# Reordering the input blocks of a gated convolution layer, with two of its taps moved to the matrix engine

## The chip, the cores and the metric

One core of a Trainium2 chip runs the whole program. The engines named below are TensorE (PE; its weight loads are PEld), VectorE (DVE), ScalarE (ACT), GpSimd (POOL) and SyncE (SP, which starts the DMA transfers of the weights). The metric is the device time of one execution in microseconds, the median of several runs.

## What is computed

A network of several layers on 512 positions of 1024 channels. The change touches the second half's odd layer only:

```python
def _odd_mixer(h, w_in, conv_w, conv_b, ln_g, ln_b, w_out):
    proj = jnp.einsum('bsd,de->bse', h, w_in)
    val = proj[..., :CONV_CHANNELS]
    gt = proj[..., CONV_CHANNELS:2 * CONV_CHANNELS]
    z = proj[..., 2 * CONV_CHANNELS:]
    g = (val * jax.nn.sigmoid(gt)).astype(jnp.float32)
...
    c = lax.conv_general_dilated(
        g, kern, window_strides=(1,), padding=[(CONV_KERNEL - 1, 0)],
        dimension_numbers=('NWC', 'WIO', 'NWC'), feature_group_count=CONV_CHANNELS)
    c = c + conv_b.astype(jnp.float32)
    mu = jnp.mean(c, axis=-1, keepdims=True)
...
    y = (jax.nn.silu(c) * jax.nn.silu(z.astype(jnp.float32))).astype(h.dtype)
    return jnp.einsum('bse,ed->bsd', y, w_out)
```

The convolution has 31 taps and is separate for each channel, so a tap is one product of a channel's row with one number. It runs over positions, and the layer norm behind it needs the mean over all 1024 channels.

## The kernel before

Channels lie on the 128 partitions, so the 1024 channels are 8 chunks, and a chunk of activations is a tile of 128x512. The layer's input matrix has 24 blocks of 1024x128: block by block a chunk of value, gate or z comes out in one of four PSUM banks (`lin`). Each block's weights are split into a high and a low part so that three fast products replace one exact one: ACT copies the loaded block into `wh` (`high_part`, line 357), POOL subtracts that from `raw` into `wl` (`low_part`, line 365), and PE multiplies (lines 1624 to 1626, 24 matmuls a block). There are four slots for weights. SP loads block b+4 when block b is done, and `high_part` and `low_part` of step b treat block b+3. POOL's count of low parts (`w_split`) is what PE waits for before a block.

Blocks 0 to 15 come as value, gate, value, gate, a pair for each of the 8 chunks, and blocks 16 to 23 are the 8 chunks of z. For a chunk:

- ACT (`gate_and_taps`) waits until the gate block is done, copies the value to `gpad` (line 1474), takes the sigmoid of the gate (line 1475), waits for POOL's product, and makes the products of the last 7 taps (line 1482, seven instructions into the buffers `taps`).
- POOL (`gate_and_sums`) multiplies value and sigmoid (`gated`, line 2094) and adds ACT's seven products in six dependent steps (line 2108).
- DVE makes the other 24 taps in PSUM, two chunks at a time with their steps in turn (lines 1521 and 1525), and adds POOL's sum (line 1529).

The order on each engine is the order of the code: each engine runs its instructions in turn, and a wait holds all that is behind it. On POOL a chunk is two low parts, the gating product, and then at once the six sums. On ACT it is two high parts, copy, sigmoid, and seven products. After the chunks come the z blocks with their Silu (line 1491). Then PE adds the 8 chunks over channels with a matrix of ones (`odd_tensor`, line 1461, which stands behind the last z block in PE's order), DVE makes the mean (line 1531) and the rest of the norm follows.

Of the kernel before, what the change touches and what calls it, by code (L numbers as in the profile page):

```python
# [8 lines left out]
ALU = mybir.AluOpType  # L9
# [3 lines left out]
P = 128  # L13
# [93 lines left out]
def build(nc, x_in, weights, vecs, consts, rel_bias, buckets, w_gates, pool_w, bst, cst, scratch, turn, out):  # L107
    ctx = ExitStack()
    with ctx:
        def sem(name):  # L110
            return ctx.enter_context(nc.semaphore(name))
# [73 lines left out]
        def region(start, n):  # L185
            return mix[:, start:start + n]
# [29 lines left out]
        cols_summed = sem("cols_summed")  # L216
        root_ready = sem("root_ready")
        diag_ready = sem("diag_ready")
        spread = sem("spread")
        line_out = sem("line_out")  # L220
        mask_loaded = sem("mask_loaded")
# [1230 lines left out]
        sig_o = chunks(region(12800, KD * T))  # L1452
        mean = region(16896, T)
        tap_acc = sig_o
        taps = [region(17408 + T * j, T) for j in range(POOL_TAPS)]

        def odd_tensor(pe):

            for c in range(KD):
                pe.wait_ge(o_conv, c + 3)  # L1460
                last = pe.matmul(banks[:, 6, :], ones, cc[:, c, :], start=(c == 0), stop=(c == KD - 1))  # L1461
            last.then_inc(o_sum, 1)
            sumsq_of(pe, squares, 0)

        def odd_scalar(act):
            act.wait_ge(o_v, 1)
            def gate_and_taps(i):
                for s in range(2):
                    if s or not isinstance(i, int):
                        high_part(act, "odd.in", 2 * s, 4 * i)  # L1470
                    high_part(act, "odd.in", 2 * s + 1, 4 * i)
                    act.wait_ge(blocks_done, BLK["odd.in"] + 2 * s + 2 + 4 * i)
                    g = gpad[:, bass.ds(2 * i + s, 1), PAD:PAD + T].rearrange("p a n -> p (a n)")
                    act.activation(g, lin[2 * s], ACT.Copy)
                    act.activation(at(sig_o, 2 * i + s), lin[2 * s + 1], ACT.Sigmoid).then_inc(tiles_freed, 2)
                    act.wait_ge(g_mul, 2 * i + s + 1)
                    act.wait_ge(tap_sum, POOL_TAPS * (2 * i + s) + 1)
                    for j in range(POOL_TAPS):
                        tap = CONV_K - POOL_TAPS + j
                        g = gpad[:, bass.ds(2 * i + s, 1), tap:tap + T].rearrange("p a n -> p (a n)")  # L1480
                        w = vec[:, bass.ds(2 * CONV_K * i + (VEC["conv_w"] + CONV_K * s + tap), 1)]
                        act.activation(taps[j], g, ACT.Copy, scale=w).then_inc(tap_prod, 1)  # L1482

            gate_and_taps(0)
            with act.Fori(1, 4) as i:
                gate_and_taps(i)
            with act.Fori(0, 2) as i:
                for m in range(4):
                    high_part(act, "odd.in", m, 4 * i + 16)
                    act.wait_ge(blocks_done, BLK["odd.in"] + 17 + m + 4 * i)  # L1490
                    act.activation(at(zz, 4 * i + m), lin[m], ACT.Silu).then_inc(tiles_freed, 1)
# [12 lines left out]
        def odd_vector(dve):  # L1504
            ts, tt, stt = dve.tensor_scalar, dve.tensor_tensor, dve.scalar_tensor_tensor
            dve.memset(gpad[:, :, 0:PAD], 0.0).then_inc(o_v, 1)
            dve.memset(mean[:, 0:8], 0.0).then_inc(o_conv, 2)
            dve.wait_ge(o_v, 1)
            cw = VEC["conv_w"]
            with dve.Fori(0, 4) as i:  # L1510

                own = CONV_K - POOL_TAPS
                gs = [gpad[:, bass.ds(2 * i + s, 1), :].rearrange("p a n -> p (a n)") for s in range(2)]
                cs_ = [banks[:, 4 + s, :] for s in range(2)]
                for tap in range(own):
                    for s in range(2):
                        w = vec[:, bass.ds(2 * CONV_K * i + (cw + CONV_K * s + tap), 1)]
                        if tap == 0:
                            dve.wait_ge(g_mul, 2 * i + s + 1)
                            dve.wait_ge(o_conv, 2 * i + s + 1)  # L1520
                            ts(cs_[s], gs[s][:, 0:T], w, vec[:, bass.ds(2 * i + (VEC["conv_b"] + s), 1)],
                               ALU.mult, ALU.add).then_inc(o_v, 1)
                        else:
                            dve.wait_ge(o_v, 2 * own * i + 2 * (tap - 1) + s + 2)
                            stt(cs_[s], gs[s][:, tap:tap + T], w, cs_[s], ALU.mult, ALU.add).then_inc(o_v, 1)
                for s in range(2):
                    dve.wait_ge(o_v, 2 * own * i + 2 * (own - 1) + s + 2)
                    dve.wait_ge(tap_sum, POOL_TAPS * (2 * i + s + 1) + 1)
                    tt(at(cc, 2 * i + s), cs_[s], at(tap_acc, 2 * i + s), ALU.add).then_inc(o_conv, 1)
            dve.wait_ge(o_sum, 1)  # L1530
            ts(mean, banks[:, 6, :], 1.0 / D, None, ALU.mult).then_inc(o_cen, 1)
# [141 lines left out]
        def _(pe):  # L1673
# [105 lines left out]
            linear("odd.in", "odd")  # L1779
            odd_tensor(pe)  # L1780
            linear("odd.out", "odd.y")
            square_tensor(pe, "final")
# [263 lines left out]
        def _(pool):  # L2046
# [40 lines left out]
            even_pool(pool)  # L2087
            split_low(pool, "odd", "odd.in")

            def gated(i, s):  # L2090
                pool.wait_ge(tiles_freed, FREE0 + TILE["odd.in"] + 4 * i + 2 * s + 2)
                pool.sem_inc(pool_turn, 1)
                g = gpad[:, bass.ds(2 * i + s, 1), PAD:PAD + T].rearrange("p a n -> p (a n)")
                pool.tensor_tensor(g, g, at(sig_o, 2 * i + s), ALU.mult).then_inc(g_mul, 1)  # L2094

            def gate_and_sums(i):
                for s in range(2):
                    if s or not isinstance(i, int):
                        low_part(pool, "odd.in", 2 * s, 4 * i)
                    low_part(pool, "odd.in", 2 * s + 1, 4 * i)  # L2100
                    gated(i, s)
                    a = at(tap_acc, 2 * i + s)
                    for j in range(1, POOL_TAPS):
                        pool.wait_ge(tap_prod, POOL_TAPS * (2 * i + s) + j + 1)
                        if j > 1:
                            pool.wait_ge(tap_sum, POOL_TAPS * (2 * i + s) + j)
                        pool.sem_inc(pool_turn, 1)
                        pool.tensor_tensor(a, taps[0] if j == 1 else a, taps[j],  # L2108
                                           ALU.add).then_inc(tap_sum, 2 if j == POOL_TAPS - 1 else 1)
            gate_and_sums(0)  # L2110
            with pool.Fori(1, 4) as i:
                gate_and_sums(i)
            with pool.Fori(4, 6) as i:
                for s in range(4):
                    low_part(pool, "odd.in", s, 4 * i)
# [132 lines left out]
```

## Time and profile before

| what | value |
|---|---|
| median of 3 runs | 2794.43 us (2792.47 to 2794.62) |
| the profiled execution | 2798.81 us, of which 2797.0 us is the span of the trace |
| mean granted TensorE clock | 0.944 of full speed |
| PE busy | 93% of the span |
| POOL busy | 46% |
| ACT, DVE busy | 36%, 35% |

The span is measured from the first to the last instruction. The shares are means over the whole program; the layer that is changed takes only its last part, from about 2526 us on, and other engines set the pace there than in the rest.

### The profile page before, as it was taken

To read this page: it belongs to the slowest core of one execution; us is meant where nothing else is said; L and a number is where in the kernel's file an instruction comes from. 1 tells how busy PE (TensorE), PEld (TensorE's weight loads), DVE (VectorE), ACT (ScalarE), POOL (GpSimd) and SP (SyncE) were. 2 spreads that over 40 slices of the span, in tenths; PEclk is the share of its full clock that TensorE was granted. 3 is DMA by queue.
4 is the path that set the end of the run, shared out by engine and by line. 5 is a ranking of instruction groups with operands and counts; after the bars stand their busy time and mean duration, and the time that the engine had idled before them with its cause. 6 is when DMAs were issued, how large, how long until landed. Compare 5 with 4: busy or idle time off the path is not lost. (4 is left out here: it accounts for less than half of the span.)

```text
span 2797.0 us, 31691 instructions
## 1 busy us (share of the span) xinstructions
PE 2591.9 (93%) x11348; PEld 2081.1 (74%) x11348; DVE 983.9 (35%) x1541; ACT 1003.4 (36%) x1351; POOL 1293.9 (46%) x683
## 2 busy tenths in 40 slices
PE   7999999899999999999999799989999986988787
PEld 5888878655788888888886676778888875766656
DVE  2222330044522211422213521634224169214973
ACT  4333333266533332433332323434333332234442
POOL 4555544300455554555543333136555453246843
PEclk9999989999999999999998899889999988998888
DMA  3233433200132333232331122022333322221211
GB/s 120 97 97 111 129 98 98 83 1 1 60 105 95 94 104 105 76 97 97 98 105 68 60 83 75 1 75 83 97 97 98 105 75 76 81 75 61 67 52 61
DMA packets 69332, 228.35 MB, mean 82 GB/s; under 512 B 8803, under 2 KB 13283, under 8 KB 69132
## 3 DMA queue, kind: packets, MB, share of 16 engines
q1 hardware_dynamic: 63456, 218.63, 24.4%
q10 hardware_dynamic: 4956, 5.61, 0.7%
q0 software_dynamic: 848, 3.15, 0.3%
q8 instruction: 46, 0.75, 0.1%
q14 instruction: 26, 0.21, 0.0%
HBM read 222.75 MB, written 6.84 MB: 82 GB/s over the span
## 5 line engine op out<-in xcount | busy, mean ns | idle before, releaser
L365 POOL TENSOR_TENSOR wl_sb<-raw_sb,wh_sb 128x1024 fp32r<-128x1024 f32 x401 | 971.2, 2425 | 1102.8 <-ACT wh_sb L357 1100.4
L1624 PE MATMUL banks<-xh_sb,wh_sb 128*128 128x512 f32 x2064 | 818.7, 397 | 77.0 <-POOL wl_sb L365 60.2
L1625 PE MATMUL banks<-xh_sb,wl_sb 128*128 128x512 f32 x2064 | 813.2, 394 | 0.0
L1626 PE MATMUL banks<-xl_sb,wh_sb 128*128 128x512 f32 x2064 | 812.5, 394 | 0.0
L357 ACT ACTIVATE wh_sb<-raw_sb 128x1024 fp32r<-128x1024 f32 x401 | 423.9, 1059 | 809.2 <-DMA raw_sb<-weights 805.6
L1624 PEld LDWEIGHTS banks<-xh_sb,wh_sb 128*128 128x128 f32 x2064 | 393.8, 191 | 168.9 <-issue 57.5
L1626 PEld LDWEIGHTS banks<-xl_sb,wh_sb 128*128 128x128 f32 x2064 | 393.6, 191 | 83.6
L1625 PEld LDWEIGHTS banks<-xh_sb,wl_sb 128*128 128x128 f32 x2064 | 394.6, 191 | 81.7
L1624 PE MATMUL banks<-hh_sb,wh_sb 128*128 128x512 f32 x704 | 273.9, 389 | 0.0
L1625 PE MATMUL banks<-hh_sb,wl_sb 128*128 128x512 f32 x704 | 273.9, 389 | 0.0
L1626 PE MATMUL banks<-hl_sb,wh_sb 128*128 128x512 f32 x704 | 273.9, 389 | 0.0
L2015 DVE TENSOR_TENSOR hf_sb<-banks,rstd_sb 128x512 f32<-128x512 f32 x88 | 60.8, 691 | 383.2 <-PE banks L1626 378.0
L2053 POOL TENSOR_TENSOR hl_sb<-hf_sb,hh_sb 128x512 f32 (+1 forms) x88 | 114.3, 1299 | 128.1 <-ACT hh_sb L1852 128.1
L394 POOL TENSOR_TENSOR xl_sb<-hf_sb,xh_sb 128x512 fp32r<-128x512 f32 x80 | 106.5, 1354 | 139.2 <-ACT xh_sb L387 91.7
L1932 DVE SCALAR_TENSOR_TENSOR xs_sb<-banks,vecs_sb,x_sb 128x512 f32<-128x512 f32 x32 | 24.0, 751 | 375.8 <-ACT hf_sb L1806 375.8
L2012 DVE TENSOR_TENSOR hf_sb<-banks,rstd_sb 128x512 f32<-128x512 f32 x88 | 60.8, 691 | 268.4 <-PE banks L1626 267.2
L1624 PEld LDWEIGHTS banks<-hh_sb,wh_sb 128*128 128x128 f32 x704 | 132.1, 188 | 27.5
L1626 PEld LDWEIGHTS banks<-hl_sb,wh_sb 128*128 128x128 f32 x704 | 132.1, 188 | 27.5
L1625 PEld LDWEIGHTS banks<-hh_sb,wl_sb 128*128 128x128 f32 x704 | 132.1, 188 | 27.3
L1852 ACT ACTIVATE hh_sb<-hf_sb 128x512 f32 (+1 forms) x88 | 55.5, 631 | 254.2 <-DVE hf_sb L2018 254.1
L1683 PE MATMUL banks<-xh_sb,wh_sb 128*128 128x512 f32 x240 | 104.8, 437 | 39.1 <-issue 24.5
L2018 DVE TENSOR_TENSOR hf_sb<-hf_sb 128x512 f32<-128x512 f32 x88 | 128.4, 1459 | 13.5 <-ACT hf_sb L1848 10.7
(357 smaller groups left out, 2706.6 us busy)
## 6 DMA issues: line engine op xcount, KB each, us to landing
raw_sb<-weights SPq DMA_DIRECT2D x404, 512.0 KB, 3.5
scratch<-scratch ACTq DMA_DIRECT2D x1, 2560.0 KB, 11.7
x_sb<-x_in SPq DMA_DIRECT2D x8, 256.0 KB, 8.7
mix_sb<-scratch POOLq DMA_DIRECT2D x1, 2048.0 KB, 9.1
out<-hf_sb SPq DMA_DIRECT2D x8, 256.0 KB, 2.2
turn<-mix_sb SPq DMA_DIRECT2D x4, 256.0 KB, 3.2
mix_sb<-turn SPq DMA_DIRECT2D x4, 256.0 KB, 4.8
turn<-mix_sb ACTq DMA_DIRECT2D x4, 256.0 KB, 2.5
```

What stands on the lines that cost most here:

```text
L357: act.activation(wh[:, slot, :], raw[:, slot, :], ACT.Copy).then_inc(w_hi, 1)
L365: pool.tensor_tensor(wl[:, slot, :], raw[:, slot, :], wh_f[:, slot, :], ALU.subtract).then_inc(w_split, 1)
L394: pool.tensor_tensor(xl[:, c, :], hf[:, c, :], xh_f[:, c, :], ALU.subtract).then_inc(xn_ready, 1)
L1624: pe.matmul(dst, wh[:, q, cols], in_hi, start=first, stop=False)
L1625: pe.matmul(dst, wl[:, q, cols], in_hi, start=False, stop=False)
L1626: return pe.matmul(dst, wh[:, q, cols], in_lo, start=False, stop=last)
L1683: pe.matmul(lin[s], wh[:, s, tile], xh[:, k, :], start=(k == 0), stop=False)
L1852: act.activation(at(hh, 2 * i + s), ht[:, s, :], ACT.Copy).then_inc(h_hi, 1)
L2012: dve.tensor_tensor(sg[:, s, :], lin[2 * s], rstd[:, :], ALU.mult).then_inc(gate_scaled, 1)
L2015: dve.tensor_tensor(ht[:, s, :], lin[2 * s + 1], rstd[:, :], ALU.mult).then_inc(tiles_freed, 2)
L2018: dve.tensor_tensor(ht[:, s, :], ht[:, s, :], sg[:, s, :], ALU.mult).then_inc(h_mul, 1)
L2053: pool.tensor_tensor(at(hl, 2 * i + s), ht[:, s, :], at(hh_f, 2 * i + s), ALU.subtract).then_inc(h_lo, 1)
```

## The change

The 24 input blocks come in groups of six, one group for a pair of chunks: value, gate, value, gate, z, z. The host packs the weights in that order. ACT, POOL, PE and DVE get this stage written out, without loops. For chunks 2 to 7 PE makes the first two taps: ACT makes four diagonal matrices of 128x128 for each pair (`diagonals`), and PE multiplies two of them with `gpad` for a chunk, in fp32 (`conv_taps`). PE does that for the even chunk of a pair behind the second gate's block, and for the odd chunk behind the pair's first z block. DVE then makes 22 taps for these chunks, and 24 for chunks 0 and 1. The bias is added in the last step instead of the first. The buffers `taps` are doubled, and the six sums of a pair's odd chunk are split, three behind each z block's low part. The ones matmuls of chunks 0 to 5 wait for chunk 5.

The core of the diff:

```diff
-        taps = [region(17408 + T * j, T) for j in range(POOL_TAPS)]
+        taps = [[region(17408 + T * (POOL_TAPS * q + j), T) for j in range(POOL_TAPS)] for q in range(2)]
+        ODD = [(kind, 2 * i + s) for i in range(4) for kind, s in
+               (("v", 0), ("g", 0), ("v", 1), ("g", 1), ("z", 0), ("z", 1))]
+        PE_TAPS = 2
...
+            def conv_taps(c):
+                pe.wait_ge(g_mul, c + 1)
+                pe.wait_ge(diag_taps, c - 1)
+                if c >= 4:
+                    pe.wait_ge(o_conv, c - 1)
+                for tap in range(PE_TAPS):
+                    last = pe.matmul(conv_bank(c), tap_diag[c // 2 % 2][2 * (c % 2) + tap], gpad[:, c, tap:tap + T],
+                                     start=(tap == 0), stop=(tap == PE_TAPS - 1))
+                last.then_inc(pe_taps, 1)
...
+                block_mm(pe, lin[b % 4], b % 4, xh, xl)
+                if kind == "g" and c % 2 and c > 1:
+                    conv_taps(c - 1)
+                if kind == "z" and c % 2 == 0 and c > 1:
+                    conv_taps(c + 1)
...
             for c in range(KD):
-                pe.wait_ge(o_conv, c + 3)
-                last = pe.matmul(banks[:, 6, :], ones, cc[:, c, :], start=(c == 0), stop=(c == KD - 1))
+                pe.wait_ge(o_conv, 8 if c < 6 else c + 3)
+                last = pe.matmul(banks[:, 4, :], ones, cc[:, c, :], start=(c == 0), stop=(c == KD - 1))
...
+            for b, (kind, c) in enumerate(ODD):
+                if b:
+                    high_part(act, "odd.in", b % 4, b - b % 4)
+                if kind == "v" and c % 2 == 0 and c:
+                    diagonals(c // 2)
+                if kind == "g":
+                    act.wait_ge(blocks_done, BLK["odd.in"] + b + 1)
+                    act.activation(gpad[:, c, PAD:PAD + T], lin[(b - 1) % 4], ACT.Copy)
+                    act.activation(sig_o[:, c, :], lin[b % 4], ACT.Sigmoid).then_inc(tiles_freed, 2)
+                    act.wait_ge(g_mul, c + 1)
+                    if c > 1:
+                        act.wait_ge(tap_sum, POOL_TAPS * (c - 1) + 1)
                     for j in range(POOL_TAPS):
...
+                for tap in range(PE_TAPS if i else 0, own):
...
+                            if i and tap == PE_TAPS:
+                                dve.wait_ge(pe_taps, c - 1)
...
+            for b, (kind, c) in enumerate(ODD):
+                if b:
+                    low_part(pool, "odd.in", b % 4, b - b % 4)
+                if kind == "g":
+                    gated(b, c)
+                elif b > 1:
+                    pair = 2 * (b // 6)
+                    if (kind, c % 2) == ("v", 1):
+                        tap_sums(pair, range(1, POOL_TAPS))
+                    elif kind == "z":
+                        tap_sums(pair + 1, range(1, 4) if c % 2 == 0 else range(4, POOL_TAPS))
```

On POOL, at the start of the stage, the kernel before has these rows (chunks 0 and 1; `wl_sb` is a low part, line 2094 the gating product, line 2108 the sums):

```order
L394 TENSOR_TENSOR xl_sb<-hf_sb,xh_sb 128x512 x3
L365 TENSOR_TENSOR wl_sb<-raw_sb,wh_sb 128x1024
L2094 TENSOR_TENSOR mix_sb<-mix_sb 128x512
L2108 TENSOR_TENSOR mix_sb<-mix_sb 128x512 x6
L365 TENSOR_TENSOR wl_sb<-raw_sb,wh_sb 128x1024 x2
```

The changed kernel has, from the same place to the gating product of chunk 2 (low parts at line 368, the gating product at 2137, the sums at 2146):

```order
L368 TENSOR_TENSOR wl_sb<-raw_sb,wh_sb 128x1024
L2137 TENSOR_TENSOR mix_sb<-mix_sb 128x512
L368 TENSOR_TENSOR wl_sb<-raw_sb,wh_sb 128x1024
L2146 TENSOR_TENSOR mix_sb<-mix_sb 128x512 x6
L368 TENSOR_TENSOR wl_sb<-raw_sb,wh_sb 128x1024
L2137 TENSOR_TENSOR mix_sb<-mix_sb 128x512
L368 TENSOR_TENSOR wl_sb<-raw_sb,wh_sb 128x1024
L2146 TENSOR_TENSOR mix_sb<-mix_sb 128x512 x3
L368 TENSOR_TENSOR wl_sb<-raw_sb,wh_sb 128x1024
L2146 TENSOR_TENSOR mix_sb<-mix_sb 128x512 x3
L368 TENSOR_TENSOR wl_sb<-raw_sb,wh_sb 128x1024 x2
L2137 TENSOR_TENSOR mix_sb<-mix_sb 128x512
```

A low part now stands between each gating product and the sums of the same chunk.

On ACT, the kernel before has for chunk 0 and the start of chunk 1 (`wh_sb` is a high part, line 1474 the copy, 1475 the sigmoid, 1482 the tap products):

```order
L357 ACTIVATE wh_sb<-raw_sb 128x1024
L1474 ACTIVATE mix_sb<-banks 128x512
L1475 ACT_TABLE_LOAD
L1475 ACTIVATE mix_sb<-banks 128x512
L1482 ACTIVATE mix_sb<-mix_sb,vecs_sb 128x512 x7
L357 ACTIVATE wh_sb<-raw_sb 128x1024 x2
```

The changed kernel has for chunk 1, the two z blocks of the pair and the start of the next pair (line 360 the high part, 1522 the copy, 1523 the sigmoid, 1529 the products, 1533 the Silu of z, 1511 the diagonals):

```order
L1529 ACTIVATE mix_sb<-mix_sb,vecs_sb 128x512 x7
L360 ACTIVATE wh_sb<-raw_sb 128x1024
L1533 ACT_TABLE_LOAD
L1533 ACTIVATE mix_sb<-banks 128x512
L360 ACTIVATE wh_sb<-raw_sb 128x1024
L1533 ACTIVATE mix_sb<-banks 128x512
L360 ACTIVATE wh_sb<-raw_sb 128x1024
L1511 ACTIVATE hf_sb<-consts_sb,vecs_sb 128x128 x4
L360 ACTIVATE wh_sb<-raw_sb 128x1024
L1522 ACTIVATE mix_sb<-banks 128x512
L1523 ACT_TABLE_LOAD
L1523 ACTIVATE mix_sb<-banks 128x512
```

The high part that follows a gating product still stands behind that chunk's seven products, and each pair now has a table load for the sigmoid and one for the Silu.

## Rows read from the trace of the kernel before

**Rows 1.** Busy time by engine in three stretches (length first), then clock and DMA.

```profile
2564.00:2597.00 33.00, 27.30 (x102) 21.52 (x101) 32.98 (x51) 15.11 (x24) 27.09 (x18) 0.87 0.21 65
2597.00:2630.00 33.00, 26.11 (x97) 20.57 (x96) 32.99 (x51) 15.09 (x24) 27.16 (x19) 0.85 0.19 64
2672.00:2703.00 31.00, 29.58 (x122) 24.14 (x123) 23.14 (x36) 10.98 (x13) 16.61 (x8) 0.94 0.24 80
```

**Rows 2.** The chain that ended last, at the end of the stage: start, length, what.

```profile
2702.32 0.23 PE banks L1626
2702.54 6.88 PE banks L1461 x16
```

**Rows 3.** Timeline of POOL: start, length, instruction, idle time before it and its releaser.

```profile
2544.07 2.37 POOL L365 TENSOR_TENSOR wl_sb<-raw_sb,wh_sb 128x1024 fp32r<-128x1024 f32 x1 [10.07 <-ACT wh_sb L357]
2546.56 1.09 POOL L2094 TENSOR_TENSOR mix_sb<-mix_sb 128x512 f32<-128x512 f32 x1
...
2565.06 1.29 POOL L2108 TENSOR_TENSOR mix_sb<-mix_sb 128x512 f32<-128x512 f32 x1 [1.54 <-ACT mix_sb L1482]
2566.52 1.30 POOL L2108 TENSOR_TENSOR mix_sb<-mix_sb 128x512 f32<-128x512 f32 x1 [0.17 <-POOL mix_sb L2108]
...
2573.63 4.68 POOL L365 TENSOR_TENSOR wl_sb<-raw_sb,wh_sb 128x1024 fp32r<-128x1024 f32 x2
2578.26 1.11 POOL L2094 TENSOR_TENSOR mix_sb<-mix_sb  x1
...
2610.71 1.10 POOL L2094 TENSOR_TENSOR mix_sb<-mix_sb  x1
...
2659.30 1.28 POOL L2094 TENSOR_TENSOR mix_sb<-mix_sb  x1
```

**Rows 4.** Timeline of ACT at the first chunk.

```profile
2542.94 1.06 ACT L357 ACTIVATE wh_sb<-raw_sb 128x1024 fp32r<-128x1024 f32 x1 [16.24 <-DMA raw_sb<-weights]
2543.90 0.58 ACT L1474 ACTIVATE mix_sb<-banks 128x512 f32<-128x512 f32 x1
2544.49 1.28 ACT L1475 ACT_TABLE_LOAD   x1
2545.78 0.60 ACT L1475 ACTIVATE mix_sb<-banks 128x512 f32<-128x512 f32 x1
2547.68 4.41 ACT L1482 ACTIVATE mix_sb<-mix_sb,vecs_sb 128x512 f32<-128x512 f32 x7 [1.30 <-POOL mix_sb L2094]
2551.99 1.99 ACT L357 ACTIVATE wh_sb<-raw_sb 128x1024 fp32r<-128x1024 f32 x2
```

**Rows 5.** Timeline of DVE: first and last pair of chunks, and the mean.

```profile
2547.99 0.81 DVE L1521 TENSOR_SCALAR banks<-mix_sb,vecs_sb 128x512 f32 x1 [22.22 <-POOL mix_sb L2094]
2563.82 0.81 DVE L1521 TENSOR_SCALAR banks<-mix_sb,vecs_sb 128x512 f32 x1 [15.02 <-POOL mix_sb L2094]
...
2663.58 30.37 DVE L1525 SCALAR_TENSOR_TENSOR banks<-mix_sb,vecs_sb,banks 128x512 f32<-128x512 f32 x46
2693.86 1.28 DVE L1529 TENSOR_TENSOR mix_sb<-banks,mix_sb 128x512 f32 x2
2709.45 0.69 DVE L1531 TENSOR_SCALAR mix_sb<-banks 128x512 f32<-128x512 f32 x1 [14.30 <-PE banks L1461]
```

**Rows 6.** Timeline of PE: the block after an idle stretch.

```profile
2560.09 0.79 PE L1624 MATMUL banks<-xh_sb,wh_sb 128*128 128x512 f32 x1 [7.79 <-POOL wl_sb L365]
2560.68 0.63 PE L1625 MATMUL banks<-xh_sb,wl_sb 128*128 128x512 f32 x1
...
2565.37 0.55 PE L1624 MATMUL banks<-xh_sb,wh_sb 128*128 128x512 f32 x1
2565.76 0.40 PE L1625 MATMUL banks<-xh_sb,wl_sb 128*128 128x512 f32 x1
2565.99 0.39 PE L1626 MATMUL banks<-xl_sb,wh_sb 128*128 128x512 f32 x1
```

**Rows 7.** ACT's instruction of 128x128 by line: count, busy time, mean ns.

```profile
L680 ACT ACTIVATE mix_sb<-banks 128x128 f32<-128x128 f32 x8 | 2.2, 271 | 0.0
```

More of the change, by code:

```diff
@@ L218, in build @@
         diag_ready = sem("diag_ready")
+        diag_taps = sem("diag_taps")
+        pe_taps = sem("pe_taps")
+        o_tap = [sem(f"o_tap{i}") for i in range(2)]
         spread = sem("spread")
@@ L1454, in build, with conv_bank, conv_weight, odd_in_tensor @@
         tap_acc = sig_o
-        taps = [region(17408 + T * j, T) for j in range(POOL_TAPS)]
+        taps = [[region(17408 + T * (POOL_TAPS * q + j), T) for j in range(POOL_TAPS)] for q in range(2)]
+        tap_diag = [[hf_f[:, P * (4 * q + j):P * (4 * q + j + 1)] for j in range(4)] for q in range(2)]
+        ODD = [(kind, 2 * i + s) for i in range(4) for kind, s in
+               (("v", 0), ("g", 0), ("v", 1), ("g", 1), ("z", 0), ("z", 1))]
+        PE_TAPS = 2
+        def conv_bank(c):
+            return banks[:, 4 + c % 4, :]
+        def conv_weight(c, tap):
+            col = VEC["conv_w"] + CONV_K * c + tap
+            return vec[:, col:col + 1]
+        def odd_in_tensor(pe, first_three):
+            def conv_taps(c):
[7 more added lines that the diff above has]
+                last.then_inc(pe_taps, 1)
+            first_three("odd.in", "odd")
+            for b in range(3, len(ODD)):
+                kind, c = ODD[b]
+                pe.wait_ge(w_split, BLK["odd.in"] + b + 1)
+                if b >= 4:
+                    pe.wait_ge(tiles_freed, FREE0 + TILE["odd.in"] + b - 3)
+                block_mm(pe, lin[b % 4], b % 4, xh, xl)
[3 more added lines that the diff above has]
+                    conv_taps(c + 1)
         def odd_tensor(pe):
             for c in range(KD):
-                pe.wait_ge(o_conv, c + 3)
-                last = pe.matmul(banks[:, 6, :], ones, cc[:, c, :], start=(c == 0), stop=(c == KD - 1))
+                pe.wait_ge(o_conv, 8 if c < 6 else c + 3)
+                last = pe.matmul(banks[:, 4, :], ones, cc[:, c, :], start=(c == 0), stop=(c == KD - 1))
             last.then_inc(o_sum, 1)
@@ L1466, in odd_scalar, with diagonals @@
             act.wait_ge(o_v, 1)
-            def gate_and_taps(i):
+            act.wait_ge(xn_ready, SPLIT["odd"] + 8)
+            def diagonals(i):
+                if i >= 3:
+                    act.wait_ge(pe_taps, 2 * (i - 2))
                 for s in range(2):
[L1469 to L1477, printed above, removed]
+                    for tap in range(PE_TAPS):
+                        last = act.activation(tap_diag[i % 2][2 * s + tap], ident, ACT.Copy,
+                                              scale=conv_weight(2 * i + s, tap))
+                    last.then_inc(diag_taps, 1)
@@ L1478, in gate_and_taps @@
                     for j in range(POOL_TAPS):
                         tap = CONV_K - POOL_TAPS + j
[L1480 to L1491, printed above, removed]
+                        act.activation(taps[c % 2][j], gpad[:, c, tap:tap + T], ACT.Copy,
+                                       scale=conv_weight(c, tap)).then_inc(tap_prod, 1)
+                if kind == "z":
+                    act.wait_ge(blocks_done, BLK["odd.in"] + b + 1)
+                    act.activation(zz[:, c, :], lin[b % 4], ACT.Silu).then_inc(tiles_freed, 1)
@@ L1508, in odd_vector @@
             dve.wait_ge(o_v, 1)
[L1509 to L1515, printed above, removed]
+            own = CONV_K - POOL_TAPS
+            done = [0, 0]
+            for i in range(4):
+                for tap in range(PE_TAPS if i else 0, own):
@@ L1516, in odd_vector @@
                     for s in range(2):
-                        w = vec[:, bass.ds(2 * CONV_K * i + (cw + CONV_K * s + tap), 1)]
+                        c = 2 * i + s
+                        g, acc_, w = gpad[:, c, tap:tap + T], conv_bank(c), conv_weight(c, tap)
                         if tap == 0:
[L1519 to L1522, printed above, removed]
-                        else:
-                            dve.wait_ge(o_v, 2 * own * i + 2 * (tap - 1) + s + 2)
-                            stt(cs_[s], gs[s][:, tap:tap + T], w, cs_[s], ALU.mult, ALU.add).then_inc(o_v, 1)
@@ L1526, in odd_vector @@
-                for s in range(2):
-                    dve.wait_ge(o_v, 2 * own * i + 2 * (own - 1) + s + 2)
-                    dve.wait_ge(tap_sum, POOL_TAPS * (2 * i + s + 1) + 1)
-                    tt(at(cc, 2 * i + s), cs_[s], at(tap_acc, 2 * i + s), ALU.add).then_inc(o_conv, 1)
+                            dve.wait_ge(g_mul, c + 1)
+                            ts(acc_, g, w, None, ALU.mult).then_inc(o_tap[s], 1)
+                        else:
+                            if i and tap == PE_TAPS:
+                                dve.wait_ge(pe_taps, c - 1)
+                            if done[s]:
+                                dve.wait_ge(o_tap[s], done[s])
+                            stt(acc_, g, w, acc_, ALU.mult, ALU.add).then_inc(o_tap[s], 1)
@@ L1530, in odd_vector @@
+                        done[s] += 1
+                for s in range(2):
+                    c = 2 * i + s
+                    dve.wait_ge(o_tap[s], done[s])
+                    dve.wait_ge(tap_sum, POOL_TAPS * (c + 1) + 1)
+                    bias = VEC["conv_b"] + c
+                    stt(cc[:, c, :], conv_bank(c), vec[:, bias:bias + 1], tap_acc[:, c, :], ALU.add,
+                        ALU.add).then_inc(o_conv, 1)
             dve.wait_ge(o_sum, 1)
-            ts(mean, banks[:, 6, :], 1.0 / D, None, ALU.mult).then_inc(o_cen, 1)
+            ts(mean, banks[:, 4, :], 1.0 / D, None, ALU.mult).then_inc(o_cen, 1)
@@ L1778, in _ @@
             spread_rate(pe, EVENT["odd.pre"], diag_post, 7)
-            linear("odd.in", "odd")
+            odd_in_tensor(pe, first_three)
             odd_tensor(pe)
@@ L2088, in _ @@
             split_low(pool, "odd", "odd.in")
[L2090 to L2115, printed above, removed]
+            def gated(b, c):
+                pool.wait_ge(tiles_freed, FREE0 + TILE["odd.in"] + b + 1)
+                pool.tensor_tensor(gpad[:, c, PAD:PAD + T], gpad[:, c, PAD:PAD + T], sig_o[:, c, :],
+                                   ALU.mult).then_inc(g_mul, 1)
@@ new lines, in tap_sums @@
+            def tap_sums(c, which):
+                a = tap_acc[:, c, :]
+                for j in which:
+                    pool.wait_ge(tap_prod, POOL_TAPS * c + j + 1)
+                    if j > 1:
+                        pool.wait_ge(tap_sum, POOL_TAPS * c + j)
+                    pool.tensor_tensor(a, taps[c % 2][0] if j == 1 else a, taps[c % 2][j],
+                                       ALU.add).then_inc(tap_sum, 2 if j == POOL_TAPS - 1 else 1)
+            for b, (kind, c) in enumerate(ODD):
[9 more added lines that the diff above has]
+                        tap_sums(pair + 1, range(1, 4) if c % 2 == 0 else range(4, POOL_TAPS))
@@ L2197 @@
     w = blocks(a["odd_w_in_2"][0])
-    w8.append(pairs(w[0:8], w[8:16]))
-    w8.append(w[16:24])
+    w8.append(np.stack([w[0:8].reshape(4, 2, *w.shape[1:])[:, 0], w[8:16][0::2], w[0:8][1::2], w[8:16][1::2],
+                        w[16:24][0::2], w[16:24][1::2]], 1).reshape(-1, *w.shape[1:]))
     w8.append(blocks(a["odd_w_out_2"][0]))
```

## The prediction

> **What bounds the stage now.** I read the busy times by stretch first. In the convolution's steady part DVE is busy for 32.98 us of 33, POOL for 27.09 and PE for 27.30 at a granted clock of 0.87 [rows 1]; from 2672 to 2703 us, where the z blocks run, PE is busy for 29.58 us of 31. The reader should see two works in a row: DVE is full first, then PE. The chain that ended last shows what closes the stage: the last z block ends at 2702.54, and the eight ones matmuls, queued behind it on PE, take 6.88 us [rows 2]. DVE had finished its last chunk at 2695.14 (2693.86 + 1.28) and idles 14.30 us until the mean at 2709.45 [rows 5]. The end of the stage is thus that mean; all behind it (2797.0 - 2709.45 = 87.6 us) keeps its order. So the question is when DVE can make the mean.
>
> The POOL timeline then shows what feeds DVE. The gating products of chunks 2 and 4 start at 2578.26 and 2610.71, so a pair of chunks takes 32.45 us, hardly less than DVE's 33 [rows 3]. After a gating product POOL waits only 1.54 us, for ACT's first two tap products, then adds at once; the low parts come after the sums, and ACT has their high parts ready by then.
>
> **What the change removes.** The z blocks no longer stand at the end, and only the ones matmuls of chunks 6 and 7 are left behind DVE. DVE loses four instructions for each later pair: 46 take 30.37 us, so one is 0.66 us [rows 5], and 2.6 us go per pair. If DVE alone set the pace, this would be a gain; it is priced below as a rival.
>
> **What the new order costs POOL and ACT.** In the changed order the instruction behind each gating product on POOL is a low part, and it needs a high part that stands on ACT behind that chunk's seven products. The products in turn need the gating product. So POOL waits for all of this, once in every chunk:
>
> - from gating product to first tap product 0.03 us (2547.65 to 2547.68) [rows 3, 4];
> - seven products until the next high part starts: 2547.68 to 2551.99, 4.31 us [rows 4];
> - from a high part's start to its low part's start: 2542.94 to 2544.07, 1.13 us [rows 3, 4].
>
> Together 5.47 us. It takes the place of the 1.54 us, because the sums are no longer in front to fill it. Buffers for two chunks' taps don't help: the wait is for ACT's order, not for a free buffer.
>
> The other terms from POOL's rows: a low part is 2.32 us (two from 2573.63 to 2578.26), six sums are 8.57 us (2565.06 to 2573.63), three half of that, a gating product 1.1 to 1.28, taken as 1.2 [rows 3]. From the even chunk's gating product to the odd one's POOL has wait, low, six sums, low, gate: 5.47 + 2.32 + 8.57 + 2.32 + 1.2 = 19.88 us. From the odd one to the next pair's: wait, low, three sums, low, three sums, two lows, gate: 5.47 + 2.32 + 4.28 + 2.32 + 4.28 + 4.63 + 1.2 = 24.50 us. A pair takes 44.4 us instead of 32.45, partly because two more low parts (4.6 us) moved in from the tail, but mostly by the two waits of 5.47. Chunk 0's gating product has the same work before it as now and ends at 2547.65. Chunk 7's then ends at 2547.65 + 4 x 19.88 + 3 x 24.50 = 2700.7; in the trace of before it ended at 2660.58 (2659.30 + 1.28) [rows 3].
>
> **What lies beside.** PE now waits in order: the taps of an odd chunk stand behind the first z block and wait for the odd chunk's gating product, and the second z block and the next pair's blocks are queued behind them. The ones matmuls are 16 records in 6.88 us for eight, so one fp32 matmul of 128x512 is 0.86 us at that clock [rows 2]; two taps are 1.72, and at half the clock 3.44. After 7.79 us idle, PE starts at 1.2 GHz (a matmul every 0.43 us) and is at 2.4 GHz (every 0.23 us) only 5.3 us later [rows 6]; a block of 24 is 5.46 us then. From the odd gating product: 3.44 for the taps, 6.4 for the second z block (1.8 us of it still slow), 10.9 for the next value and gate, then copy, table load and sigmoid on ACT, 2543.90 to 2546.38, 2.48 us [rows 4]: 23.2 us. POOL reaches that gating product at 24.50 - 1.2 = 23.3. This is a tie, so I allow 1 us for the hops, twice (chunks 4 and 6): 2.0 us.
>
> The diagonals are twelve ACT instructions of 128x128; the nearest row has 0.27 us each [rows 7], so 1.1 us a pair, behind a high part that POOL needs later; I cost them at nothing. Their cover is ACT's wait for the gate block; without it they would add at most 3 x 1.1. The waits for PSUM banks (chunk c - 4 summed by DVE) are over long before, since DVE now idles between pairs.
>
> **A rule weighed.** A switch between copy and sigmoid with a load costs 1.28 us of load [rows 4], and the sigmoid starts at its end (2545.78 against 2544.49 + 1.28 = 2545.77), so nothing more is paid. The Trainium skill ("ScalarE: Activation LUTs", section "What ACT_TABLE_LOAD costs") counts about 2.66 us for every switch to a different set, a load and a drain, and its section on table sets advises doing all calls of one set together, which this change gives up. By that figure the tie would be lost by 1.4 us at chunks 4 and 6, an estimate of 2.8 us more; the row shows no drain, and I go by the row.
>
> **The sum.** Chunk 7's gating product at 2700.7 + 2.0 = 2702.7. Its taps on PE, which has idled for several us: 3.4 (1.7 at full clock). DVE then has 43 steps of 0.66 = 28.4 (chunk 6's first step is already done) and two final adds, 1.4 (two were 1.28 [rows 5]; the new form has one operand more): 2735.9. Two ones matmuls, the first 0.7 us before that, on a PE that has idled for some 15 us: 2.7 more (1.0 at full clock). The mean starts at 2738.6 instead of 2709.45: 29.2 us later, 1.0%. The profiled execution would be 2798.81 + 29.2 = 2828.0; it lies 4.4 us above the median of 2794.43, so I predict 2824 for the median.
>
> The bounds: downward, no tie (2.0), taps and ones at full clock (1.7 + 1.7), and the 0.17 us gaps between dependent sums [rows 3] gone with the loop's bookkeeping (at most 0.17 x 36 = 6): +17.8, 2812. Upward, the clock.
>
> **The rivals.**
>
> *PE sets the pace at the even gating products.* If PE stays at 1.2 GHz for all three blocks behind the taps, they take 3 x 10.2, and the path is 3.44 + 30.6 + 2.48 = 36.5 instead of 23.3 us: 13.2 more, at chunks 4 and 6, 26.4 in all, 2850. For it speaks that PE waits several us per pair; against it that PE got back to 2.4 GHz within a block in the rows [rows 6]. A part of it is likelier than the whole.
>
> *Faster: the wait is not there.* If the high part were ready when POOL comes to it, POOL's own work would set the pace: 33.4 us a pair, chunk 7 gated 7 x 5.47 + 2 = 40 us earlier, at 2662, DVE done at 2694, the mean at 2695, 14 us earlier than now: 2780. It decides where the wait falls below about 1.5 us (5.47 - 27 / 7). Against it speaks ACT's order: in the trace, too, the high parts start at 2551.99, after the seventh product [rows 4].
>
> *Faster: DVE sets the end.* DVE starts in earnest with chunk 1's gating product at 2567.5, needs 31.3 us for pair 0 (2563.82 to 2595.14) and 30.4 for each of the others: 2690, the mean at 2691: 18 us earlier, 2776. It needs POOL to gate a pair in under 31 us; its lows, gates and sums alone are 33.4.
>
> *No change.* The wait cut to about a quarter, so that 7 x 4 us of it go.
>
> **Chances.** The alternation of POOL and ACT as summed, 2812 to 2833: 0.74. PE's cold clock on top, 2833 to 2850: 0.14. Faster by one of the two: 0.08. Within 0.2% (5.6 us, about what a measurement of this kernel can tell from no change): 0.04. So slower is 0.88. The range takes the first case and the nearer half of the second.
>
> **What would show it.** POOL's gating products of a pair's even chunks 44 to 46 us apart, the low part behind each of them waiting about 5.5 us for ACT's `wh_sb`; DVE idle about 15 us before each pair, waiting for PE's taps; PE idle before each odd chunk's taps; the mean near 2738. If POOL's wait for the high part is under 2 us, the main term is wrong; if the even gating products wait for ACT's sigmoid, PE has won the tie.

## The result and the profile after

The changed kernel takes 2823.03 us (median of 4 runs, 2821.97 to 2824.1) against 2794.52 us before: a ratio of 1.0103, with a 95% interval of 1.0085 to 1.012. It is slower by 28.5 us; 2824 was predicted. The profiled execution took 2824.1 us, with a span of 2822.3 us.

POOL's timeline, to be held against [rows 3], in the second pair (chunks 2 and 3). In the new code the low part is line 368, the gating product 2137, the sums 2146:

```profile
2589.06 1.11 POOL L2137 TENSOR_TENSOR mix_sb<-mix_sb 128x512 f32<-128x512 f32 x1
2595.63 2.41 POOL L368 TENSOR_TENSOR wl_sb<-raw_sb,wh_sb 128x1024 fp32r<-128x1024 f32 x1 [5.46 <-ACT wh_sb L360]
2598.00 6.91 POOL L2146 TENSOR_TENSOR mix_sb<-mix_sb 128x512 f32<-128x512 f32 x5
...
2606.30 2.34 POOL L368 TENSOR_TENSOR wl_sb<-raw_sb,wh_sb 128x1024 fp32r<-128x1024 f32 x1
2608.59 1.26 POOL L2137 TENSOR_TENSOR mix_sb<-mix_sb 128x512 f32<-128x512 f32 x1
2615.31 2.40 POOL L368 TENSOR_TENSOR wl_sb<-raw_sb,wh_sb 128x1024 fp32r<-128x1024 f32 x1 [5.46 <-ACT wh_sb L360]
...
2628.32 4.77 POOL L368 TENSOR_TENSOR wl_sb<-raw_sb,wh_sb 128x1024 fp32r<-128x1024 f32 x2
2633.05 1.09 POOL L2137 TENSOR_TENSOR mix_sb<-mix_sb 128x512 f32<-128x512 f32 x1
...
2696.70 1.26 POOL L2137 TENSOR_TENSOR mix_sb<-mix_sb 128x512 f32<-128x512 f32 x1
```

Behind each of the eight gating products the low part has waited 5.46 or 5.47 us for ACT's `wh_sb`. From the gating product of chunk 2 to that of chunk 4 it is 43.99 us (2589.06 to 2633.05), where it was 32.45 before.

The chain of work that ended last shows the same wait from its other side, at the last pair (parts: start, length, what):

```profile
2677.16 1.06 POOL mix_sb L2137
2678.24 4.41 ACT mix_sb L1529 x7
2682.65 0.96 ACT wh_sb L360
2683.68 2.39 POOL wl_sb L368
...
2694.44 2.30 POOL wl_sb L368
2696.74 1.23 POOL mix_sb L2137
2698.01 3.80 PE banks L1478 x4
2701.83 27.16 DVE banks L1566 x42
...
2730.15 0.75 DVE mix_sb L1573
2730.95 3.79 PE banks L1498 x4
2734.77 0.70 DVE mix_sb L1576
```

It goes from POOL's gating product to ACT's seven products and high part, and back to POOL's low part. Behind chunk 7's gating product follow PE's two taps, DVE's 22 taps for each of two chunks, the last ones matmuls and the mean.

DVE's timeline, against [rows 5], and below it PE's wait at chunk 3:

```profile
2613.73 28.41 DVE L1566 SCALAR_TENSOR_TENSOR banks<-mix_sb,vecs_sb,banks 128x512 f32<-128x512 f32 x43 [14.75 <-PE banks L1478]
2642.04 1.41 DVE L1573 SCALAR_TENSOR_TENSOR mix_sb<-banks,vecs_sb,mix_sb 128x512 f32<-128x512 f32 x2
2643.36 0.75 DVE L1566 SCALAR_TENSOR_TENSOR banks<-mix_sb,vecs_sb,banks 128x512 f32<-128x512 f32 x1
2657.78 28.41 DVE L1566 SCALAR_TENSOR_TENSOR banks<-mix_sb,vecs_sb,banks 128x512 f32<-128x512 f32 x43 [13.67 <-PE banks L1478]
...
2734.77 0.69 DVE L1576 TENSOR_SCALAR mix_sb<-banks 128x512 f32<-128x512 f32 x1 [3.21 <-PE banks L1498]
```

```profile
2609.91 3.78 PE L1478 MATMUL banks<-mix_sb,hf_sb 128*128 128x512 f32 x4 [10.17 <-POOL mix_sb L2137]
2612.70 1.26 PE L1669 MATMUL banks<-xh_sb,wh_sb 128*128 128x512 f32 x1
2613.80 0.40 PE L1670 MATMUL banks<-xh_sb,wl_sb 128*128 128x512 f32 x1
```

DVE was full before; now it idles 13.7 to 14.8 us ahead of each later pair. PE waits 10.17 us for the gating product of chunk 3 (5.77 and 5.65 us at chunks 5 and 7), then makes its two taps at the low clock (3.78 us; the granted clock is 0.50 up to 2613.20). PE is named as DVE's releaser, but what ended PE's own wait is POOL's gating product, and that ends the trail where the chain has it.

Busy time by engine in two stretches, against [rows 1]:

```profile
2600.00:2615.00 15.00, 5.09 (x11) 2.77 (x12) 1.27 (x2) 5.11 (x8) 9.26 (x7) 0.66 0.11 36
2615.00:2645.00 30.00, 30.00 (x130) 24.13 (x129) 29.11 (x45) 16.84 (x25) 23.33 (x15) 1.00 0.27 88
```

PE and DVE are full for 30 us; in the 15 us before, DVE is nearly idle (1.27 us) and PE works for a third of the time (5.09 us).

From the stage's first DVE instruction, a memset, to the mean it was 2709.45 - 2525.49 = 183.96 us before, and is 2734.77 - 2522.56 = 212.21 us: 28.25 more, where the medians differ by 28.5. (The two profiled executions differ by 25.3 only, since the memset came 2.93 us earlier in the second.) Split at the gating products, the 28.25 are 1.50 up to the end of chunk 0's, 38.81 from there to the end of chunk 7's (112.93 before, 151.74 now), and 12.06 less from there to the mean (48.87 before, 36.81 now). So the shorter end that the change was made for did come; the chain of gating products cost more. Behind the mean the span is as long as it was (2797.0 - 2709.45 = 87.55; 2822.3 - 2734.77 = 87.53).

### The profile page after: what moved, and what is told of

It reads as the page before. It is cut to its first block, busy times and chain, and to the rows that moved or that the text cites. A ratio compares the mean times of both kernels' runs of the same rounds, so it can differ in the third digit from the quotient of the medians.

```text
span 2822.3 us, 31080 instructions
## 1 busy us (share of the span) xinstructions
PE 2594.8 (92%) x11372; PEld 2079.6 (74%) x11372; DVE 971.5 (34%) x1529; ACT 1011.5 (36%) x1366; POOL 1293.3 (46%) x683
## 4 chain that ended last, share of the span: by engine, by line
PE 73%; POOL 7%; issue 7%; DVE 6%; ACT 5%; DMA 2%; SPq 0%; POOLq 0%; DVEq 0%; ACTq 0%
PE banks L1669 19%; PE banks L1670 19%; PE banks L1671 19%; POOL wl_sb L368 4%; PE banks L1728 2%; POOL mix_sb L2146 2%; PE banks L1729 2%; PE banks L1733 2%; DMA raw_sb<-weights 2%; PE banks L1615 2%; ACT mix_sb L1529 1%; DVE banks L1566 1%; PE banks L813 1%; PE banks L1623 1%; PE banks L584 1%
## 5 line engine op out<-in xcount | busy, mean ns | idle before, releaser
L2063 DVE TENSOR_TENSOR hf_sb<-hf_sb 128x512 f32<-128x512 f32 x88 | 129.8, 1475 | 11.9 <-ACT hf_sb L1893 9.1
```

Source lines behind the costliest of these rows:

```text
L2063: dve.tensor_tensor(ht[:, s, :], ht[:, s, :], sg[:, s, :], ALU.mult).then_inc(h_mul, 1)
```

## Experiments

The theory is that of the prediction: POOL waits behind each gating product, because the next high part stands on ACT behind seven products which need that gating product. Its rivals: (P) PE's wait in order for the odd chunk's gating product and the low clock behind it set the pace; (L) the alternation of sigmoid and Silu does, by its table loads.

**The high part ahead of the products.**

```diff
-                if b:
+                if b and ODD[b - 1][0] != "g":
                     high_part(act, "odd.in", b % 4, b - b % 4)
...
                     act.activation(sig_o[:, c, :], lin[b % 4], ACT.Sigmoid).then_inc(tiles_freed, 2)
+                    high_part(act, "odd.in", (b + 1) % 4, b + 1 - (b + 1) % 4)
                     act.wait_ge(g_mul, c + 1)
```

> The changed kernel, with ACT's high part that follows a gating product moved ahead of the chunk's seven tap products (behind the sigmoid, before the wait for the gating product). Theory (POOL waits 5.46 us behind each gating product because the next high part stands behind ACT's products): the wait goes, POOL runs at its own work of about 33.4 us a pair instead of 44, chunk 7 is gated between 2665 and 2673 us instead of 2698, and the mean moves 27 to 35 us earlier: 2788 to 2796 us. Rival P (PE waits in order for the odd chunk's gating product, and its cold clock behind that delays the next pair's blocks): that order is untouched, so at most a few us: 2813 to 2823. Rival L (a table load for the sigmoid and one for the Silu in each pair): the loads are untouched, 2820 to 2825.

Measured: 2793.22 us (10 runs), a ratio to the kernel before of 0.9999 (0.999 to 1.0009). One moved instruction a chunk takes back all of the loss. POOL's timeline of this run, at the first pair and from chunk 3 on:

```profile
2543.47 1.09 POOL L2138 TENSOR_TENSOR mix_sb<-mix_sb 128x512 f32<-128x512 f32 x1
2544.51 2.41 POOL L368 TENSOR_TENSOR wl_sb<-raw_sb,wh_sb 128x1024 fp32r<-128x1024 f32 x1
2546.88 7.06 POOL L2147 TENSOR_TENSOR mix_sb<-mix_sb 128x512 f32<-128x512 f32 x5
...
2577.53 1.11 POOL L2138 TENSOR_TENSOR mix_sb<-mix_sb 128x512 f32<-128x512 f32 x1
...
2591.71 1.26 POOL L2138 TENSOR_TENSOR mix_sb<-mix_sb 128x512 f32<-128x512 f32 x1
...
2612.58 2.40 POOL L368 TENSOR_TENSOR wl_sb<-raw_sb,wh_sb 128x1024 fp32r<-128x1024 f32 x1 [3.05 <-ACT wh_sb L360]
2615.68 1.09 POOL L2138 TENSOR_TENSOR mix_sb<-mix_sb 128x512 f32<-128x512 f32 x1 [0.69 <-ACT mix_sb L1523]
```

The low part now follows the gating product without a wait (only behind those of chunks 4 and 6 does it wait, 1.27 and 1.18 us), and the first pair takes 34.06 us (2543.47 to 2577.53). The second takes 38.15 (to 2615.68): there POOL waits 3.05 us for a high part and 0.69 us for the sigmoid, both late because PE was (ACT's next high parts wait 3.2 us for loads, which start when PE has done a block). From the end of chunk 0's gating product to that of chunk 7's it is 125.65 us, against 151.74. So rival P is wrong for the changed kernel; that it is the next bound once POOL is free is tried below. PE stops there for the gating product of chunk 3:

```profile
2593.02 3.67 PE L1478 MATMUL banks<-mix_sb,hf_sb 128*128 128x512 f32 x4 [4.40 <-POOL mix_sb L2138]
```

**The sums ahead of the low part.**

```diff
             for b, (kind, c) in enumerate(ODD):
-                if b:
-                    low_part(pool, "odd.in", b % 4, b - b % 4)
                 if kind == "g":
+                    low_part(pool, "odd.in", b % 4, b - b % 4)
                     gated(b, c)
...
+                if b and kind != "g":
+                    low_part(pool, "odd.in", b % 4, b - b % 4)
```

> The changed kernel, with POOL's sums put ahead of the low part in the steps behind a gating product and at the z blocks. Theory: POOL then waits only for two tap products (1.54 us in the kernel before) and adds while ACT makes the high part, so 7 x 3.9 = 27 us go from the chain of gating products; the low parts come later, which may cost PE some of it: 2793 to 2803 us. Rivals P and L: nothing is changed for PE's waits or the table loads, 2815 to 2825.

Measured: 2797.45 us (10 runs), ratio 1.0014 (1.0005 to 1.0024). As forecast: the same wait can be filled on POOL instead of being taken away on ACT, and most of the loss goes. Behind the first gating product POOL now waits 1.45 us, for tap products, and adds:

```profile
2546.60 6.94 POOL L2146 TENSOR_TENSOR mix_sb<-mix_sb 128x512 f32<-128x512 f32 x5 [1.45 <-ACT mix_sb L1529]
```

**No taps on PE.**

```diff
-                if kind == "g" and c % 2 and c > 1:
-                    conv_taps(c - 1)
-                if kind == "z" and c % 2 == 0 and c > 1:
-                    conv_taps(c + 1)
...
-                for tap in range(PE_TAPS if i else 0, own):
+                for tap in range(own):
```

The diagonals and DVE's wait for PE's taps go with them; DVE's first tap of a chunk waits for its bank instead.

> The changed kernel without the two taps on PE: no diagonals, no conv matmuls, and DVE makes 24 taps in every chunk. Theory: the gating products keep their 44 us a pair, since nothing of ACT's and POOL's order is changed; at the end 3.9 us between chunk 7's gating product and DVE's start go, and 4 to 5 more DVE steps of 0.66 us come: within 2 us of the changed kernel, 2820 to 2824. Rival P: PE no longer waits for a gating product and keeps its clock, the pairs come closer to the kernel before's 33 us: 2790 to 2805. Rival L: no change.

Measured: 2820.62 us (4 runs), ratio 1.0096 (1.0079 to 1.0113). Nothing is left on PE that waits for a gating product, and the loss is there all the same; the gating products of chunks 2 and 4 are 43.96 us apart (2585.21 to 2629.17), against 43.99 in the changed kernel. That speaks against rival P. For the changed kernel the taps on PE are worth nothing.

**No table loads for the Silu.**

```diff
-                    act.activation(zz[:, c, :], lin[b % 4], ACT.Silu).then_inc(tiles_freed, 1)
+                    act.activation(zz[:, c, :], lin[b % 4], ACT.Sigmoid).then_inc(tiles_freed, 1)
```

> The changed kernel with a sigmoid in place of the Silu of z, which leaves out the product with z there: all of the stage's functions are then in one table, and seven of its eight table loads go. Theory: the loads lie beside POOL's waits, so nothing: 2821 to 2825. Rival L: 1.28 us for each load on the path would be 9 us (2814), and at the 2.66 us for a switch that the Trainium skill counts (ScalarE: Activation LUTs, What ACT_TABLE_LOAD costs) an estimate of 19 us (2804). Rival P: if the sigmoid's load decides when the even chunks are gated, about 1.3 us each at three chunks, 4 us.

Measured: 2821.05 us (4 runs), ratio 1.0101 (1.0085 to 1.0118). By the groups of instructions ACT's stage held eight such loads of 1283 ns in the changed kernel (the first two lines), and one now (the third):

```profile
L1523 ACT ACT_TABLE_LOAD x4 | 5.1, 1283 | 0.0
L1533 ACT ACT_TABLE_LOAD x4 | 5.1, 1283 | 0.1
...
L1523 ACT ACT_TABLE_LOAD x1 | 1.3, 1283 | 0.0
```

Seven fewer changed nothing that can be told from the 2823.03. Rival L is out. So here a switch between the sets cost the program nothing, neither the load's 1.28 us nor the 2.66 us that the Trainium skill counts ("ScalarE: Activation LUTs", section "What ACT_TABLE_LOAD costs"). The loads lie beside POOL's work: at chunks 2, 4 and 6 of the changed kernel the sigmoid behind its load ended 6.96, 0.41 and 0.26 us before POOL came to the gating product.

**The kernel before with one thing of the change.** On POOL a low part is put between a chunk's gating product and its sums; all else is the kernel before, with one low part fewer left for behind the chunks.

```diff
                 for s in range(2):
-                    if s or not isinstance(i, int):
-                        low_part(pool, "odd.in", 2 * s, 4 * i)
                     low_part(pool, "odd.in", 2 * s + 1, 4 * i)
                     gated(i, s)
+                    low_part(pool, "odd.in", 2 - 2 * s, 4 * i + 4 * s)
                     a = at(tap_acc, 2 * i + s)
...
-            with pool.Fori(4, 6) as i:
-                for s in range(4):
-                    low_part(pool, "odd.in", s, 4 * i)
+            for s in range(1, 8):
+                low_part(pool, "odd.in", s % 4, 16 + s - s % 4)
```

> The kernel before with one thing of the change: on POOL a low part stands between a chunk's gating product and its sums, and one fewer ahead of the gating product. Blocks in their old order, no diagonals, no second tap buffers. Theory: each of the eight gating products is followed by a wait of about 5.5 us for the high part instead of 1.5, which moves chunk 7's gating product 7 x 3.9 = 27 us later and with it the z blocks: 2817 to 2826 us. Rival (the change's time comes from the z blocks in between, the diagonals or PE's waits): none of these is here, so as before, 2792 to 2798.

Measured: 2825.84 us (4 runs), ratio 1.0106 (1.0091 to 1.012). This alone makes a loss as large as the change's, with the blocks in their old order, no diagonals and single tap buffers. The chain of gating products is 139.85 us here, 26.92 more than in the kernel before, where 27 were forecast. The totals agree (30.05 and 28.5 us more) because two other terms of the changed kernel nearly cancel: its chain is 11.89 us longer still, mainly by the low parts that moved into the pairs, and its shorter end gives 12.06 back. POOL waits 5.46 to 5.75 us behind the gating products of chunks 0 to 6. Its timeline of this run:

```profile
2584.63 1.09 POOL L2094 TENSOR_TENSOR mix_sb<-mix_sb  x1
2591.47 2.38 POOL L365 TENSOR_TENSOR wl_sb<-raw_sb,wh_sb 128x1024 fp32r<-128x1024 f32 x1 [5.75 <-ACT wh_sb L357]
2602.32 2.34 POOL L365 TENSOR_TENSOR wl_sb<-raw_sb,wh_sb 128x1024 fp32r<-128x1024 f32 x1
2604.62 1.28 POOL L2094 TENSOR_TENSOR mix_sb<-mix_sb  x1
```

**The high part ahead, and the odd chunk's taps behind the second z block.** On top of the first experiment:

```diff
-                if kind == "z" and c % 2 == 0 and c > 1:
-                    conv_taps(c + 1)
+                if kind == "z" and c % 2 and c > 1:
+                    conv_taps(c)
```

> The changed kernel with ACT's high part ahead of the products, and PE's taps for the odd chunk behind the pair's second z block instead of the first. Theory (PE's wait in order for the odd chunk's gating product is what lengthens the later pairs to 38 us once POOL is freed): the gating product is there when PE comes to it, PE works without a stop, pairs take 34 to 36.2 us (six blocks of 5.46 and two taps' matmuls of 1.72 twice), and DVE starts a pair up to one block later: 2786 to 2792 us. Rival (the pairs are long for another reason, such as the loads): no change from the 2793 of the high part ahead alone, or later by the one block, 2793 to 2799.

Measured: 2791.61 us (10 runs), ratio 0.9988 (0.9979 to 0.9997). PE no longer stops for the gating product. The taps of chunk 3 take 1.88 us here, at 2.4 GHz:

```profile
2592.19 1.88 PE L1478 MATMUL banks<-mix_sb,hf_sb 128*128 128x512 f32 x4
```

POOL's gating products of the later pairs are 34.15 and 34.13 us apart (2575.83, 2609.98, 2644.11), and no longer 38.15: it was PE's stop that lengthened them. DVE's pairs start 36.17 and 36.13 us apart (2594.10, 2630.27, 2666.40 in its timeline), and PE is busy for all of that time: its own work, six blocks of 5.46 and twice 1.72, is the bound. By the totals this run can hardly be told from the one with the high part ahead alone, as their intervals overlap; it is the traces that tell them apart. With POOL freed, the taps on PE cost more than they save, as the next run shows.

**The high part ahead, and no taps on PE.** The first and the third edit together.

> The changed kernel with both edits at once: ACT's high part ahead of the products, and no taps on PE. In the run with the high part ahead alone, the first pair took 34.1 us between gating products, and the later ones 38, because PE waits in order for the odd chunk's gating product and its blocks and loads come late. Theory (once POOL is freed, PE's wait for the gating product is the next bound, and it goes with the taps): all pairs take 34.1, chunk 7 is gated some 117 us after chunk 0, and DVE needs 48 x 0.66 + 1.4 from there: 7 us less than with the high part ahead alone, 2783 to 2789 us, faster than the kernel before. Rival (DVE needs its taps on PE): four more DVE steps in each later pair, 2.6 us a pair: 2796 to 2802.

Measured: 2785.79 us (6 runs, 2781.15 to 2790.1), ratio 0.9962 (0.995 to 0.9973): faster than both kernels. DVE's timeline of this run:

```profile
2598.22 0.75 DVE L1558 TENSOR_SCALAR banks<-mix_sb,vecs_sb 128x512 f32<-128x512 f32 x1 [1.17 <-POOL mix_sb L2133]
2598.89 30.38 DVE L1562 SCALAR_TENSOR_TENSOR banks<-mix_sb,vecs_sb,banks 128x512 f32<-128x512 f32 x46
2629.17 1.41 DVE L1569 SCALAR_TENSOR_TENSOR mix_sb<-banks,vecs_sb,mix_sb 128x512 f32<-128x512 f32 x2
...
2697.41 1.40 DVE L1569 SCALAR_TENSOR_TENSOR mix_sb<-banks,vecs_sb,mix_sb 128x512 f32<-128x512 f32 x2
2702.02 0.69 DVE L1572 TENSOR_SCALAR mix_sb<-banks 128x512 f32<-128x512 f32 x1 [3.21 <-PE banks L1494]
```

DVE waits 1.1 to 1.2 us a pair, and POOL's gating products are 34.1 us apart. All three engines are nearly full: of 34.13 us (2598.22 to 2632.35) PE is busy for 33.39, DVE for 33.01 and POOL for 31.92. From the memset to the mean it is 176.03 us, 7.93 less than in the kernel before, because the mean stands 3.21 us behind DVE's last sum instead of 14.30 [rows 5]: the z blocks are no longer ahead of the ones matmuls. That is what the new order of blocks gives once POOL doesn't wait. No run parts it from the doubled buffers or the place of the bias.

**The clock at the end.** The same with thirty more matmuls on PE while it waits for chunk 6:

```diff
             for c in range(KD):
+                if c == 6:
+                    for _ in range(30):
+                        pe.matmul(banks[:, 5, :], ones, cc[:, 0, :], start=True, stop=True)
                 pe.wait_ge(o_conv, 8 if c < 6 else c + 3)
```

> The run with the high part ahead and no taps on PE, with thirty more fp32 matmuls of 128x512 on PE between the ones matmuls of chunk 5 and those of chunk 6, into a bank that nobody reads then. They fill the 27.8 us in which PE waits there for DVE, and change no result. Theory (the last two ones matmuls take 3.8 us, and not 1.8, because PE comes to them at half the clock after a long idle stretch): the matmuls at 2.4 GHz take 0.87 us each, 26 in all, the two ones matmuls 1.8 to 1.9 us, and the mean comes 1.9 us earlier behind DVE's last sum, for a total of 2782 to 2786. Rival (two dependent fp32 matmuls take that long in any case, or the weight load before them does): still 3.8 us, no change; if the thirty overrun chunk 6, the mean comes later by the overrun.

Measured: 2784.1 us (10 runs), ratio 0.9965 (0.9956 to 0.9975), so not to be told from the run without them (0.9962). The traces do show the step, in PE's timelines of the run without them (first line) and of this one, and in DVE's of this one:

```profile
2698.21 3.78 PE L1494 MATMUL banks<-mix_sb,consts_sb 128*128 128x512 f32 x4 [27.80 <-DVE mix_sb L1569]
...
2662.61 25.91 PE L1495 MATMUL banks<-mix_sb,consts_sb 128*128 128x512 f32 x60
2690.53 1.98 PE L1497 MATMUL banks<-mix_sb,consts_sb 128*128 128x512 f32 x4 [2.02 <-DVE mix_sb L1572]
```

```profile
2692.56 0.69 DVE L1575 TENSOR_SCALAR mix_sb<-banks 128x512 f32<-128x512 f32 x1 [1.42 <-PE banks L1497]
```

The two last ones matmuls take 1.98 us instead of 3.78, and DVE waits 1.42 us for them instead of 3.21. PE's granted clock over the two is 0.50 without the thirty and 1.00 with them, with the same weights and the same dependence. So it was the low clock behind the idle stretch that made them slow.

## Why the prediction was right

- **The wait.** 5.47 us was worked out from three rows, and 5.46 to 5.47 was measured, eight times. The first, second and fifth experiment take it away, fill it, and make it in the kernel before; the time follows each time, by 25.6 to 30.1 us.
- **POOL's halves.** 19.88 us was forecast from an even to the odd gating product, and 19.68 came (2590.17 to 2609.85, end to end); 24.50 from there to the next pair, and 24.29 came (to 2634.14). From the end of chunk 0's gating product to that of chunk 7's: 153.0 without the tie, 151.74 measured (2546.22 to 2697.96).
- **The tie.** The step that failed was the 2.0 us "for the hops, twice". POOL won: its gating product of chunk 4 started at 2633.05 right behind its low parts, ACT's sigmoid had ended at 2632.64 (2632.04 + 0.60 in ACT's timeline, below). From the odd gating product POOL took 23.20 us and ACT 22.79, where 23.3 and 23.2 were forecast, so both terms were right to 0.4 us and nothing was to be added. I had let the z block behind the slow taps start at the low clock; from its second matmul on it ran at the high one, as the row at 2613.80 shows (the next starts follow 0.23 us apart). The load starts where the copy ends (2630.14 + 0.60) and the sigmoid where the load ends, so nothing was paid beyond the load.

```profile
2630.74 1.28 ACT L1523 ACT_TABLE_LOAD   x1
2632.04 0.60 ACT L1523 ACTIVATE mix_sb<-banks 128x512 f32<-128x512 f32 x1
```

- **The low clock of PE's taps and of the last ones matmuls.** Taps: 3.4 forecast, 3.87 from the gating product's end to DVE's start. Ones: 2.7 forecast, 3.22 measured (2731.55 to 2734.77). Both were mis-sized by some 0.5 us: two such matmuls took 3.79 and 3.80 us instead of 3.44, and the rest lies in the starts of one engine behind the other. For the ones matmuls the last experiment shows that 1.80 of the 3.78 us were the clock's.
- **DVE's tail.** 28.4 + 1.4 forecast; 29.72 measured (2701.83 to 2731.55).
- **The start.** "The same work before it" left out that this stretch varies between executions: from the memset to the end of chunk 0's gating product 22.16 us in the trace of before and 23.66 in that of the changed kernel; but 22.24 with the high part ahead, and 23.66 with the old order of blocks and the low part moved. Over all ten traces it is 22.1 to 22.2 us in six and 23.4 to 23.7 in four, and the runs without taps on PE and without the Silu's loads, which are the changed kernel up to there, are among the six. In the first 2 us behind the memset PE's granted clock is 0.50 in the trace of the changed kernel and 1.00 in that of before. So 1.5 of the 28.25 us is no part of the change; why the clock rose later there was not tried.
- **A row misread.** The rival in which DVE sets the end takes 2595.14 as the end of pair 0. No row has that; the pair's last sums end at 2596.10, as the line below shows (2594.82 + 1.28). That rival would have come out 1 us later, which changes no chance.

```profile
2594.82 1.28 DVE L1529 TENSOR_TENSOR mix_sb<-banks,mix_sb 128x512 f32 x2
```

- **What was luck.** The mean was forecast 213.1 us behind the memset, and came after 212.2. POOL's halves (1.3) and the tie (2.0) were too long; the taps and the ones (0.5 each) and the start (1.5) were too short. That these nearly cancel is luck, and without it the forecast would have been up to 3.3 us off; the wait, seven times in the sum, is not.

## What to carry to other kernels

When two engines work in turn on one chunk, write down for each what stands in front of the instruction that the other waits for. Here a preparation for the next block, with no tie to the chunk at hand, stood behind seven products on one engine and ahead of six sums on the other, and made a chain of two engines out of work that had run beside them. Before giving work to a third engine, look at which engine is full in that stage: taps taken from DVE were worth nothing while POOL's chain set the pace, and cost time once it didn't.

## What was not expected of the hardware

Two fp32 matmuls of 128x512 in a row took 1.88 to 1.98 us at 2.4 GHz, and 3.78 to 3.80 us at 1.2 GHz (granted clock 0.50).

How long PE stays at 1.2 GHz after an idle stretch can't be read from one row, as the prediction did with the 5.3 us of [rows 6]. After 7.79 us without work the low clock lasted for 5.3 us in the kernel before, but for 3.2 us after 2.22 us without work in the same trace (2576.11 to 2579.26). In the changed kernel it lasted for 3.9 us after 10.17 us without work (2609.91 to 2613.80). In the kernel before with one thing of the change, five stretches followed 5.05 to 5.12 us without work each, with the same kind of matmuls, and the low clock lasted from 3.1 us (from 2665.03) to 6.1 us (from 2644.89). No run here shows what decides it.
